# Merge gates stored raw, their sigmoids moved from the attention stage to the stage of the branches

## The chip, the cores and the metric

One Trainium2 chip, all 8 cores. Every core runs the same program on its own 64 of the 512 rows of the sequence (plus 2 rows before them, for the convolution: Q = 66), and no core talks to another. The metric is the device time of the slowest core in microseconds (us); lower is better.

In the rows of the profile the engines are PE (TensorE: matmuls; PEld its weight loads), ACT (ScalarE: activation functions and copies), DVE (VectorE), POOL (GpSimd, here an issuer of transfers) and SP (the sync engine, which issues the weight loads). An `ACT_TABLE_LOAD` is an instruction of ScalarE that the kernel's text does not have; the trace shows it ahead of some activations and counts it under their lines.

## The reference

One layer of a decoder on x of 512 rows and 2048 columns, in float32. What matters here is the merge of two attentions A and B by gates:

```
h = rms_norm(x)
(q_n, ..., q_f, k_f, v_f, f_l, m_a, m_b) = split(h @ w_in)
y_nsa = nsa_attention(...)        # compressed, selected and window branches, 8 heads
y_fox = fox_attention(...)        # forgetting attention, 8 heads
merged = sigmoid(m_a) * (y_nsa @ w_branch_nsa) + sigmoid(m_b) * (y_fox @ w_branch_fox)
x = x + merged @ w_out
x = x + (gelu(causal_dwconv(u)) * v) @ w_down,   [u, v] = rms_norm(x) @ w_up
return rms_norm(x)
```

The merge gates m_a and m_b have 2048 columns each.

## The kernel before, in words

Every weight matrix is streamed from HBM once. A chunk is 128x2048 (1 MiB) and is worked on in two halves of 1024 columns. Each half is split into a high and a low part so that three matmuls give a product of full precision: ScalarE copies the half into `w_hi` (`split_high`, L809; in the late stages `late_high`, L919), VectorE subtracts that from the half into `w_lo` (`split_low`, L1044; `late_low`, L1207), and TensorE multiplies (L435 to L437). A few buffers of the split are used in turn, 3 at first and 5 later, and a split waits until TensorE has used the one it overwrites.

The halves are worked on in one order that all engines share, the list `HALVES`. It has the early weights: keys, values, and "own", the 48 chunks that a core multiplies with its own 66 rows. Own chunks 0 to 15 give the queries, 16 to 31 gate m_a and 32 to 47 gate m_b; four chunks make one group of 512 columns, so there are four groups of queries (g = 0 to 3) and eight of gates (g = 4 to 11). When a group's last half is through TensorE, ScalarE takes it out of its bank two halves later, in `take` (L822): a sigmoid with the scale of the row, into `gate_m`, which is kept until the branches. The queries are taken the same way, with a copy (L820).

The first gate is taken before the attention stage. Then follow 32 steps of attention: for each of the 8 heads of A a compressed, a selected and a window step, and 8 forgetting steps for B. With each step go some halves of the early weights, four quarters of key halves at first, from the fifth step on two own halves. ScalarE's work in such a step is in this order: two `split_high`, a gate if one is due, the copy of the transposed probabilities (`pt_sb`, L893 or L895) and in some steps of a result (`y_hi`, L900), and the exponential of the step's logits (L904). VectorE does the last step's division, two `split_low`, and the logits (L1191), for which the exponential waits (L1197, L1199). In the forgetting steps VectorE also adds a mask to the next step's bias row (L1153). These rows are loaded by POOL (L1357) into three places in turn; each load waits until the place has been used and until the load before it has landed. By the order of `HALVES` gates 2 to 7 fall into steps 8, 12, 16, 20, 24 and 28 (selected, window, compressed, selected, window, forgetting); the eighth gate comes after the last exponential.

After that come the late weights (`LATE`): 8 chunks of branch A, 8 of branch B, 16 of the output projection, 132 of the feed-forward part. They go through a ring of 13 places of 1 MiB. SP issues their loads in order (L392): the first six between the loads of the early ring (L405), the next ones when the last scores, values and early halves are done, and from the fourteenth on when VectorE has split the half that used the place. `late_take` holds what engines do with results, four halves behind the split (`LAG`). Every two chunks of a branch complete 512 columns; VectorE multiplies them with the gate (L1219, which waits for the counter of all `take`s, `res_kept`), adds the two branches (L1222), and TensorE transposes the sum (L679).

The functions that the diff touches, and what calls them:

Of the kernel before, what the change touches and what calls it, by code (L numbers as in the profile page):

```python
# [23 lines left out]
Q = OWN + HALO  # L24
# [30 lines left out]
CHUNK, HALF, WIDE = 2048, 1024, 512  # L55
# [36 lines left out]
RESULTS = [(k_, i_) for k_, i_, h_ in HALVES if h_ == 1 and k_ == "own" and i_ % 4 == 3]  # L92
# [105 lines left out]
def build(nc, t_in):  # L198
    F32, F32R = mybir.dt.float32, mybir.dt.float32r
    ACT, ALU, AX = mybir.ActivationFunctionType, mybir.AluOpType, mybir.AxisListType  # L200
# [27 lines left out]
    gate_m = place("gate_m", [P, 2, D_MODEL])  # L228
# [21 lines left out]
    r_own = place("r_own", [P, 2])  # L250
# [60 lines left out]
    def sem(name):  # L311
        return ctx.enter_context(nc.semaphore(name))
# [15 lines left out]
    key_kept, val_kept_act, val_kept_dve, res_kept = (  # L328
        sem(n) for n in ("key_kept", "val_kept_act", "val_kept_dve", "res_kept"))
# [9 lines left out]
    pt_done, pt_kept, pv_done, yh_ok, y_ok = (sem(n) for n in ("pt_done", "pt_kept", "pv_done", "yh_ok", "y_ok"))  # L339

    late_hi, late_lo, late_used = sem("late_hi"), sem("late_lo"), sem("late_used")
    br_kept, merged_ok, tm_done, mh_ok, m_ok = (
        sem(n) for n in ("br_kept", "merged_ok", "tm_done", "mh_ok", "m_ok"))
    xt_in, gf_in = sem("xt_in"), sem("gf_in")
    x1_ok, sq1_ok, v1_ok, s1_ok, r1_ok, th_done, h2h_ok, h2_ok = (
        sem(n) for n in ("x1_ok", "sq1_ok", "v1_ok", "s1_ok", "r1_ok", "th_done", "h2h_ok", "h2_ok"))
# [13 lines left out]
    def res_bank(i):  # L360

        r = RES_OF["own", i | 3]
        return r, pb[RES_BANKS[r % 2]]

    def cmp_result(i):

        return pb[CMP_BANK][:, P * (i // 2):P * (i // 2) + 2 * GROUPS * N_CMP]
# [389 lines left out]
    def _(act):  # L757
        A = nc.scalar.activation
# [52 lines left out]
        def take(n):  # L811

            kind, i, _ = HALVES[n]
            if kind == "own" and i % 4 == 3:
                act.wait_ge(kv_used, ORD[n] + 1)
                g, src = i // 4, res_bank(i)[1]
                if g < 4:
                    if g >= 1:
                        act.wait_ge(tq_done, g)
                    A(q_tok[0:Q, :], src[0:Q, :], ACT.Copy, scale=r_own[0:Q, 1:2]).then_inc(res_kept, 1)  # L820
                else:
                    A(gate_m[0:Q, (g - 4) // 4, WIDE * (g % 4):WIDE * (g % 4) + WIDE], src[0:Q, :], ACT.Sigmoid, scale=r_own[0:Q, 0:1]).then_inc(res_kept, 1)  # L822
            elif kind == "cmp" and i % 2 == 1:
                act.wait_ge(raw_used, ORD[n] + 1)
                A(g_cmp[:, i // 2, :], cmp_result(i)[:, (i // 2) * GROUPS * N_CMP:(i // 2 + 1) * GROUPS * N_CMP], ACT.Gelu_apprx_tanh).then_inc(c1_ok, 1)
            elif kind == "val" and i % 4 == 3:
                act.wait_ge(kv_used, ORD[n] + 1)
                dst = val_view(i // 4)
                if i // 4 == 1:
                    act.wait_ge(raw_used, ORD[LAST_HALF["cmp", 3]] + 1)  # L830
                A(dst[0], pb[VAL_BANKS[0]][:], ACT.Copy, scale=r_tok[:, 0:1])
                A(dst[1], pb[VAL_BANKS[1]][:], ACT.Copy, scale=r_tok[:, 1:2]).then_inc(val_kept_act, 1)
# [88 lines left out]
        def late_take(n):  # L921

            kind, i, half = LATE_HALVES[n]
            if n in TURN_M:
                g = TURN_M[n]
                act.wait_ge(tm_done, g + 1)
                A(ho_hi[:, 4 * g:4 * g + 4, :].rearrange("p k q -> p (k q)"), pb[TURN_BANKS[g % 2]][:, 0:4 * Q], ACT.Copy).then_inc(mh_ok, 1)
            if n == LATE_END["u", i] and kind == "u" and i % 4 == 3:
                g = i // 4
                act.wait_ge(late_used, n + 1)  # L930
                if g >= 1:
                    act.wait_ge(tu_done, g)
                else:
                    act.wait_ge(v1_ok, 1)
                    A(rs[0:Q, 1:2], rs[0:Q, 0:1], ACT.Sqrt).then_inc(s1_ok, 1)
                    act.wait_ge(r1_ok, 1)
                A(u_sb[0:Q, :], pb[U_BANK][0:Q, :], ACT.Copy, scale=r_own[0:Q, 0:1]).then_inc(u_kept, 1)
            if n - 1 in TURN_U:
                g = TURN_U[n - 1]
                act.wait_ge(conv_ok, g + 1)  # L940
                if g >= 1:
                    act.wait_ge(a32_ok, g)
                A(gel[:], conv[:], ACT.Gelu_apprx_tanh).then_inc(gelu_ok, 1)
            if kind == "v" and i % 4 == 3 and half == 1:
                g = i // 4
                act.wait_ge(late_used, n + 1)
                if g >= 1:
                    act.wait_ge(tv_done, g)
                A(v_sb[0:OWN, :], pb[V_BANK][0:OWN, :], ACT.Copy, scale=r_own[0:OWN, 0:1]).then_inc(v_kept, 1)
            if n in TURN_V:  # L950
                g = TURN_V[n]
                act.wait_ge(a32_ok, g + 1)
                if g >= 2:
                    act.wait_ge(late_used, LATE_END["down", 4 * (g - 2) + 3] + 1)
                A(a_hi[:, g % 2], a32[:], ACT.Copy).then_inc(ah_ok, 1)
            if n == LATE_END["out", KT - 1]:
                norm_ffn()
# [19 lines left out]
        n, m = EARLY_HALVES, 0  # L977
        for a in range(N_STEPS):
# [3 lines left out]
            n, m = to, late_made(a)  # L982
            attend(a)
        take(len(HALVES) - 1)
        n = m
# [17 lines left out]
    def _(dve):  # L1003
# [206 lines left out]
        def late_take(n):  # L1210

            kind, i, half = LATE_HALVES[n]
            if kind in ("bra", "brb") and i % 2 == 1 and half == 1:

                g, m = i // 2, int(kind == "brb")
                src, c = pb[KEY_BANKS[(g + 4 * m) % 2]][0:Q, :], slice(WIDE * g, WIDE * g + WIDE)
                dve.wait_ge(res_kept, len(RESULTS))
                dve.wait_ge(late_used, n + 1)
                V.tensor_tensor(gate_m[0:Q, m, c], src, gate_m[0:Q, m, c], ALU.mult).then_inc(br_kept, 1)  # L1219
                if m:  # L1220
                    dve.wait_ge(br_kept, 4 + g + 1)
                    V.tensor_tensor(gate_m[0:Q, 1, c], gate_m[0:Q, 0, c], gate_m[0:Q, 1, c], ALU.add).then_inc(merged_ok, 1)  # L1222
            if n in TURN_M:
                g = TURN_M[n]
                dve.wait_ge(mh_ok, g + 1)
                d = slice(4 * g, 4 * g + 4)
                V.tensor_tensor(ho_lo[:, d, :].rearrange("p k q -> p (k q)"), pb[TURN_BANKS[g % 2]][:, 0:4 * Q],
                                ho_hi[:, d, :].rearrange("p k q -> p (k q)").bitcast(F32), ALU.subtract).then_inc(m_ok, 1)
            if (kind, i, half) == ("u", 3, 1):
                root_ffn()  # L1230
            if n in TURN_U:

                g = TURN_U[n]
                dve.wait_ge(tu_done, g + 1)
                if g >= 1:
                    dve.wait_ge(gelu_ok, g)
                for w in (2, 1, 0):
                    for c in range(4):
                        f = 4 * g + c
                        u = pb[TURN_BANKS[0]][:, c * Q + 2 - w:c * Q + 2 - w + OWN]  # L1240
                        tap = cols[:, C_CW[w] + f:C_CW[w] + f + 1]
                        if w == 2:
                            last = V.tensor_scalar(conv[:, c, :], u, tap, cols[:, C_CB + f:C_CB + f + 1], ALU.mult, ALU.add)
                        else:
                            last = V.scalar_tensor_tensor(conv[:, c, :], u, tap, conv[:, c, :], ALU.mult, ALU.add)
                    if w:
                        link(last)
                last.then_inc(conv_ok, 1)
            if n in TURN_V:

                g = TURN_V[n]
                dve.wait_ge(tv_done, g + 1)
                dve.wait_ge(gelu_ok, g + 1)
                if g >= 1:
                    dve.wait_ge(a_ok, g)
                V.tensor_tensor(a32[:].rearrange("p f q -> p (f q)"), gel[:].rearrange("p f q -> p (f q)"), pb[TURN_BANKS[1]][:, 0:4 * OWN],
                                ALU.mult).then_inc(a32_ok, 1)
            if n - 1 in TURN_V:
                g = TURN_V[n - 1]
                dve.wait_ge(ah_ok, g + 1)  # L1260
                V.tensor_tensor(a_lo[:, g % 2], a32[:], a_hi[:, g % 2].bitcast(F32), ALU.subtract).then_inc(a_ok, 1)
            if n == LATE_END["out", KT - 1]:
                norm_ffn(n)
# [29 lines left out]
        n, m = EARLY_HALVES, 0  # L1293
        for a in range(N_STEPS):
# [4 lines left out]
            n, m = to, late_made(a)  # L1299
            logits(a)  # L1300

        n = m
# [11 lines left out]
        for b in range(4):  # L1314
            c = slice(WIDE * b, WIDE * b + WIDE)
# [5 lines left out]
        for b in range(4):  # L1321
            c = slice(WIDE * b, WIDE * b + WIDE)
# [148 lines left out]
```

## Time and profile before

| | |
|---|---|
| time, median of 3 runs | 1124.01 us (1121.08 to 1134.08) |
| the profiled execution | 1116.49 us |
| its span on the slowest core | 1114.7 us |
| spans of the eight cores | 1097.3 to 1114.7 us |
| PE, DVE, ACT busy | 1043.7, 713.9, 618.6 us |
| moved by transfers | 270.79 MB |

The rows further down come from the profiled execution, on the slowest core (core 0) unless another is named; times within it count from the start of its span. A row of a timeline begins with the start and the length of an instruction, and ends, in brackets, with the idle time of its engine before it and what ended that. A busy TensorE is not TensorE at its peak, since matmuls overlap. The rest of the 1116.49 us lies around the span.

### The profile page before, as it was taken

To read this page: it belongs to the slowest core of one execution; us is meant where nothing else is said; L and a number is where in the kernel's file an instruction comes from. 1 tells how busy PE (TensorE), PEld (TensorE's weight loads), DVE (VectorE), ACT (ScalarE), POOL (GpSimd) and SP (SyncE) were. 2 spreads that over 40 slices of the span, in tenths; PEclk is the share of its full clock that TensorE was granted. 3 is DMA by queue.
4 is the path that set the end of the run, shared out by engine and by line. 5 is a ranking of instruction groups with operands and counts; after the bars stand their busy time and mean duration, and the time that the engine had idled before them with its cause. 6 is when DMAs were issued, how large, how long until landed. Compare 5 with 4: busy or idle time off the path is not lost.

```text
span 1114.7 us, 12367 instructions; the slowest of 8 cores (1097.3 to 1114.7 us)
## 1 busy us (share of the span) xinstructions
PE 1043.7 (94%) x4644; PEld 690.0 (62%) x4644; DVE 713.9 (64%) x976; ACT 618.6 (55%) x772; POOL 15.4 (1%) x32
## 2 busy tenths in 40 slices
PE   4889999999999999999998999889999999999995
PEld 3667877777777777655555665555555555555553
DVE  2551332343433323476787899789999988888886
ACT  3731422333333222377777777777777777667664
POOL 1100000000000000000000000000000000000000
PEclk9989999999999999899998999899999999999998
DMA  8831545555466322498897899999999999999992
GB/s 264 235 138 38 168 149 170 150 157 170 127 178 163 114 95 100 134 319 288 261 256 255 267 340 315 348 350 326 349 345 334 342 346 337 338 345 341 334 348 86
DMA packets 50455, 270.79 MB, mean 243 GB/s; under 512 B 6263, under 2 KB 6519, under 8 KB 28185
## 3 DMA queue, kind: packets, MB, share of 16 engines
q1 hardware_dynamic: 46976, 256.40, 70.2%
q10 hardware_dynamic: 1805, 9.68, 2.8%
q0 software_dynamic: 1616, 3.94, 1.5%
q8 instruction: 37, 0.61, 0.2%
q14 instruction: 21, 0.17, 0.1%
HBM read 269.43 MB, written 0.56 MB: 242 GB/s over the span
## 4 chain that ended last, share of the span: by engine, by line
PE 58%; DMA 21%; DVE 10%; ACT 7%; issue 3%; ACTq 0%; SPq 0%; DVEq 0%
DMA ring<-in_w_up_v 15%; PE bank L435 14%; PE bank L436 13%; PE bank L437 13%; PE bank L503 4%; PE bank L505 4%; PE bank L504 4%; DVE w_lo L1044 4%; DVE w_lo L1207 3%; DMA x<-in_x_all 3%; ACT w_hi L809 3%; PE bank L466 2%; DMA ring<-in_w_own 2%; ACT w_hi L919 1%; DMA xt<-in_x_rows 1%
## 5 line engine op out<-in xcount | busy, mean ns | idle before, releaser
L1207 DVE TENSOR_TENSOR w_lo<-ring,w_hi 128x1024 fp32r<-128x1024 f32 x328 | 384.5, 1221 | 54.6 <-ACT w_hi L919 53.3
L919 ACT ACTIVATE w_hi<-ring 128x1024 fp32r<-128x1024 f32 x328 | 332.8, 1053 | 66.0 <-PE bank L437 30.9
L1044 DVE TENSOR_TENSOR w_lo<-ring,w_hi 128x1024 fp32r<-128x1024 f32 x152 | 183.2, 1223 | 224.3 <-ACT w_hi L809 224.1
L809 ACT ACTIVATE w_hi<-ring 128x1024 fp32r<-128x1024 f32 x152 | 156.9, 1052 | 224.1 <-PE bank L437 74.8
L435 PE MATMUL bank<-w_hi,ho_hi 128*66 128x512 f32 (+1 forms) x608 | 252.3, 415 | 8.3 <-DVE w_lo L1044 4.0
L436 PE MATMUL bank<-w_lo,ho_hi 128*66 128x512 f32 (+1 forms) x608 | 241.7, 398 | 0.0
L437 PE MATMUL bank<-w_hi,ho_lo 128*66 128x512 f32 (+1 forms) x608 | 241.2, 397 | 0.0
L435 PE MATMUL bank<-h_hi,w_hi 128*128 128x512 f32 x256 | 106.7, 417 | 24.9 <-DVE h_lo L1039 14.7
L435 PEld LDWEIGHTS bank<-w_hi,ho_hi 128*66 128x66 f32 (+1 forms) x608 | 83.6, 138 | 71.2 <-issue 8.4
L437 PEld LDWEIGHTS bank<-w_hi,ho_lo 128*66 128x66 f32 (+1 forms) x608 | 83.6, 137 | 58.8 <-issue 1.7
L436 PEld LDWEIGHTS bank<-w_lo,ho_hi 128*66 128x66 f32 (+1 forms) x608 | 83.6, 137 | 56.7 <-issue 7.1
L436 PE MATMUL bank<-h_lo,w_hi 128*128 128x512 f32 x256 | 103.4, 404 | 0.0
L437 PE MATMUL bank<-h_hi,w_lo 128*128 128x512 f32 x256 | 103.4, 404 | 0.0
L503 PE MATMUL bank<-w_hi,h_hi 128*128 128x512 f32 x192 | 76.3, 397 | 3.4 <-DVE w_lo L1044 1.8
L435 PE MATMUL bank<-w_hi,a_hi 128*64 128x512 f32 x176 | 71.4, 406 | 7.8 <-DVE w_lo L1207 7.8
L505 PE MATMUL bank<-w_hi,h_lo 128*128 128x512 f32 x192 | 75.8, 395 | 0.0
L504 PE MATMUL bank<-w_lo,h_hi 128*128 128x512 f32 x192 | 75.7, 394 | 0.0
L435 PEld LDWEIGHTS bank<-h_hi,w_hi 128*128 128x128 f32 x256 | 49.7, 194 | 39.9 <-issue 17.5
L436 PE MATMUL bank<-w_lo,a_hi 128*64 128x512 f32 x176 | 70.6, 401 | 0.0
L437 PE MATMUL bank<-w_hi,a_lo 128*64 128x512 f32 x176 | 70.1, 398 | 0.0
L437 PEld LDWEIGHTS bank<-h_hi,w_lo 128*128 128x128 f32 x256 | 49.6, 194 | 12.0
L436 PEld LDWEIGHTS bank<-h_lo,w_hi 128*128 128x128 f32 x256 | 49.8, 195 | 11.5 <-issue 0.5
(200 smaller groups left out, 853.7 us busy)
## 6 DMA issues: line engine op xcount, KB each, us to landing
ring<-in_w_own SPq DMA_DIRECT2D x96, 512.0 KB, 5.7
ring<-in_w_up_u SPq DMA_DIRECT2D x44, 1024.0 KB, 29.8
ring<-in_w_up_v SPq DMA_DIRECT2D x44, 1024.0 KB, 31.2
ring<-in_w_down SPq DMA_DIRECT2D x44, 1024.0 KB, 32.0
ring<-in_w_key SPq DMA_DIRECT2D x32, 512.0 KB, 4.4
ring<-in_w_out SPq DMA_DIRECT2D x16, 1024.0 KB, 18.8
ring<-in_w_val SPq DMA_DIRECT2D x24, 512.0 KB, 4.8
ring<-in_w_bra SPq DMA_DIRECT2D x8, 1024.0 KB, 10.5
```

Of the source, the lines that this page charges most:

```text
L435: mm(dst, l_hi, r_hi, start=first, stop=False)
L436: mm(dst, l_hi, r_lo, start=False, stop=False)
L437: return mm(dst, l_lo, r_hi, start=False, stop=final)
L466: last = mm(cmp_result(i).rearrange("p (g c) -> p g c", g=2 * GROUPS), ring1[slot][:, k * P:k * P + P], tok[:, :, part:part + N_CMP, j], s ...
L503: mm(bank[:], h_hi[:, kk, tk], w_hi[b][:, w], start=kk == 0, stop=False)
L504: mm(bank[:], h_hi[:, kk, tk], w_lo[b][:, w], start=False, stop=False)
L505: last = mm(bank[:], h_lo[:, kk, tk], w_hi[b][:, w], start=False, stop=kk == KT - 1)
L809: A(w_hi[b][:], ring1[slot][:], ACT.Copy).then_inc(kv_hi, 1)
L919: A(w_hi[b][:], ring2[slot][:, HALF * (n % 2):HALF * (n % 2) + HALF], ACT.Copy).then_inc(late_hi, 1)
L1044: V.tensor_tensor(w_lo[b][:], ring1[ring1_slot(n)[0]][:], w_hi[b][:].bitcast(F32), ALU.subtract).then_inc(kv_lo, 1)
L1207: V.tensor_tensor(w_lo[b][:], ring2[slot][:, HALF * (n % 2):HALF * (n % 2) + HALF], w_hi[b][:].bitcast(F32), ALU.subtract).then_inc(late_l ...
```

## The change

The eight evictions of gates in `take` become copies with the same scale, and the sigmoid is computed in place in `late_take` on ScalarE: at the first half of every even chunk of a branch, so once for each of the eight groups, before the other work of that place. A new counter, `sig_ok`, is raised by each sigmoid, and VectorE's product waits for the sigmoid of its own group in place of the counter of all `take`s.

```
@@ take, on ScalarE
                 else:
-                    A(gate_m[0:Q, (g - 4) // 4, WIDE * (g % 4):WIDE * (g % 4) + WIDE], src[0:Q, :], ACT.Sigmoid, scale=r_own[0:Q, 0:1]).then_inc(res_kept, 1)
+                    A(gate_m[0:Q, (g - 4) // 4, WIDE * (g % 4):WIDE * (g % 4) + WIDE], src[0:Q, :], ACT.Copy, scale=r_own[0:Q, 0:1]).then_inc(res_kept, 1)
...
@@ late_take, on ScalarE
             kind, i, half = LATE_HALVES[n]
+            if kind in ("bra", "brb") and i % 2 == 0 and half == 0:
+
+                m, c = int(kind == "brb"), slice(WIDE * (i // 2), WIDE * (i // 2) + WIDE)
+                A(gate_m[0:Q, m, c], gate_m[0:Q, m, c], ACT.Sigmoid).then_inc(sig_ok, 1)
             if n in TURN_M:
...
@@ late_take, on VectorE
-                dve.wait_ge(res_kept, len(RESULTS))
+                dve.wait_ge(sig_ok, 4 * m + g + 1)
                 dve.wait_ge(late_used, n + 1)
                 V.tensor_tensor(gate_m[0:Q, m, c], src, gate_m[0:Q, m, c], ALU.mult).then_inc(br_kept, 1)
```

## Rows read from the trace of the kernel before

**Rows 1.** The page's chain that ended last: shares of the span by engine.

```profile
PE 58%; DMA 21%; DVE 10%; ACT 7%; issue 3%; ACTq 0%; SPq 0%; DVEq 0%
```

**Rows 2.** Busy time by stretch: PE, PEld, DVE, ACT, POOL, then PEclk, DMA share, GB/s.

```profile
480.00:600.00 120.00, 111.22 (x559) 67.68 (x559) 91.79 (x187) 88.49 (x147) 5.78 (x11) 0.99 0.90 279
620.00:670.00 50.00, 50.00 (x230) 29.95 (x229) 48.95 (x51) 38.77 (x40) 1.06 (x2) 1.00 1.00 329
670.00:1080.00 410.00, 395.13 (x1731) 228.41 (x1730) 358.07 (x451) 298.83 (x340) 0.00 (x0) 0.98 1.00 340
```

**Rows 3.** Waits of SP, 480 to 600 us: total, times, longest.

```profile
SPq L405 <- DVE w_lo L1044: 86.9, 40, 4.9
```

**Rows 4.** ACT by line: count, total us and mean ns, idle us before.

```profile
L822 ACT ACT_TABLE_LOAD x8 | 10.3, 1283 | 0.1
...
L904 ACT ACT_TABLE_LOAD x7 | 9.0, 1283 | 0.1
...
L822 ACT ACTIVATE gate_m<-bank,r_own 66x512 f32<-66x512 f32 x8 | 5.5, 684 | 0.1
...
L820 ACT ACTIVATE q_tok<-bank,r_own 66x512 f32<-66x512 f32 x4 | 2.7, 680 | 0.3 <-PE bank L437 0.3
...
L969 ACT ACTIVATE sq<-x 66x512 f32<-66x512 f32 x4 | 2.5, 636 | 0.1
```

**Rows 5.** Timeline of ACT: start, length, instruction, idle time before it and its releaser.

```profile
369.59 1.06 ACT L809 ACTIVATE w_hi<-ring 128x1024 fp32r<-128x1024 f32 x1 [5.15 <-PE bank L437]
...
483.65 0.72 ACT L904 ACTIVATE p_sb<-p_sb,st 66x512 f32<-66x512 f32 x1
...
488.64 0.72 ACT L904 ACTIVATE p_sb<-p_sb,st 66x512 f32<-66x512 f32 x1 [2.00 <-DVE st L1199]
...
493.12 0.32 ACT L904 ACTIVATE p_sb<-p_sb,st 66x31 f32<-66x31 f32 x1 [1.05 <-DVE st L1197]
...
496.30 0.22 ACT L893 ACTIVATE pt_sb<-bank 31x66 f32<-31x66 f32 x1 [0.86 <-PE bank L621]
...
497.70 0.72 ACT L904 ACTIVATE p_sb<-p_sb,st 66x512 f32<-66x512 f32 x1 [0.26 <-DVE st L1199]
...
504.01 0.72 ACT L904 ACTIVATE p_sb<-p_sb,st 66x512 f32<-66x512 f32 x1
...
518.05 0.72 ACT L904 ACTIVATE p_sb<-p_sb,st 66x512 f32<-66x512 f32 x1 [1.84 <-DVE st L1199]
...
524.35 0.32 ACT L904 ACTIVATE p_sb<-p_sb,st 66x31 f32<-66x31 f32 x1
...
538.40 0.32 ACT L904 ACTIVATE p_sb<-p_sb,st 66x31 f32<-66x31 f32 x1 [1.50 <-DVE st L1197]
...
544.22 0.72 ACT L904 ACTIVATE p_sb<-p_sb,st 66x512 f32<-66x512 f32 x1
...
579.52 0.72 ACT L904 ACTIVATE p_sb<-p_sb,st 66x512 f32<-66x512 f32 x1 [1.60 <-DVE st L1199]
...
585.92 0.72 ACT L904 ACTIVATE p_sb<-p_sb,st 66x512 f32<-66x512 f32 x1
```

**Rows 6.** Timeline of PE after the last exponential.

```profile
607.42 0.70 PE L624 MATMUL bank<-ident,p_sb 66*128 66x66 f32 x4 [3.46 <-DVE p_sb L1172]
```

**Rows 7.** Timelines of POOL and DVE: bias rows of the forgetting steps.

```profile
563.33 0.53 POOL L1357 DMA_DIRECT2D bias<-after_dram  x1 [13.52 <-DVE st L1191]
...
595.43 0.53 POOL L1357 DMA_DIRECT2D bias<-after_dram  x1 [7.75 <-DMA bias<-after_dram]
...
600.75 0.68 DVE L1153 TENSOR_TENSOR bias<-bias,mask 66x512 f32<-66x512 f32 x1
```

**Rows 8.** Landing times of the bias rows, 540 to 612 us.

```profile
DMA to landing us min/median/max: 3.4/5.8/7.8
```

**Rows 9.** Timeline of DVE on core 5: its last bias row.

```profile
600.15 0.69 DVE L1153 TENSOR_TENSOR bias<-bias,mask 66x512 f32<-66x512 f32 x1 [0.84 <-DMA bias<-after_dram]
```

**Rows 10.** Timeline of ACT in the branch stage; the row repeats at each split.

```profile
623.88 1.06 ACT L919 ACTIVATE w_hi<-ring 128x1024 fp32r<-128x1024 f32 x1 [0.33 <-PE bank L437]
```

More of the change, by code:

```diff
@@ L341, in build @@
     late_hi, late_lo, late_used = sem("late_hi"), sem("late_lo"), sem("late_used")
-    br_kept, merged_ok, tm_done, mh_ok, m_ok = (
-        sem(n) for n in ("br_kept", "merged_ok", "tm_done", "mh_ok", "m_ok"))
+    sig_ok, br_kept, merged_ok, tm_done, mh_ok, m_ok = (
+        sem(n) for n in ("sig_ok", "br_kept", "merged_ok", "tm_done", "mh_ok", "m_ok"))
     xt_in, gf_in = sem("xt_in"), sem("gf_in")
@@ L821, in take @@
                 else:
-                    A(gate_m[0:Q, (g - 4) // 4, WIDE * (g % 4):WIDE * (g % 4) + WIDE], src[0:Q, :], ACT.Sigmoid, scale=r_own[0:Q, 0:1]).then_inc(res_kept, 1)
+                    A(gate_m[0:Q, (g - 4) // 4, WIDE * (g % 4):WIDE * (g % 4) + WIDE], src[0:Q, :], ACT.Copy, scale=r_own[0:Q, 0:1]).then_inc(res_kept, 1)
             elif kind == "cmp" and i % 2 == 1:
@@ L923, in late_take @@
             kind, i, half = LATE_HALVES[n]
+            if kind in ("bra", "brb") and i % 2 == 0 and half == 0:
+                m, c = int(kind == "brb"), slice(WIDE * (i // 2), WIDE * (i // 2) + WIDE)
+                A(gate_m[0:Q, m, c], gate_m[0:Q, m, c], ACT.Sigmoid).then_inc(sig_ok, 1)
             if n in TURN_M:
@@ L1216, in late_take @@
                 src, c = pb[KEY_BANKS[(g + 4 * m) % 2]][0:Q, :], slice(WIDE * g, WIDE * g + WIDE)
-                dve.wait_ge(res_kept, len(RESULTS))
+                dve.wait_ge(sig_ok, 4 * m + g + 1)
                 dve.wait_ge(late_used, n + 1)
```

## The prediction

> **What bounds the kernel now.** I read the chain of waits first. It gives TensorE 58%, transfers 21%, VectorE 10% and ScalarE 7% of the span [rows 1]: the average of stages with different limits, so the next view is the busy time by stretch. From 620 to 1080 us the DMA engines are fully busy (share 1.00 in both stretches) at 329 to 340 GB/s [rows 2]. There the stream of late weights sets the pace, whatever the engines do, and the end lies where that stream ends. When it can start is set by the attention stage: its loads wait for the last scores, the last values and the last halves of the early ring.
>
> In the attention stage from 480 to 600 us no engine is full: DMA share 0.90, ScalarE 88.49 and VectorE 91.79 of 120 us [rows 2]. The sync queue spends 86.9 of these 120 us waiting for VectorE to free a slot [rows 3], so it issues each load as soon as there is room. What paces this stretch is seen in ScalarE's timeline [rows 5]: a step runs exponential, two high splits, then VectorE's two low splits and the next logits, then the next exponential, which waits for VectorE. This loop across two engines takes the same time in each step of a kind. Start to start, 483.65 to 488.64 is 4.99 us (into a window step), 488.64 to 493.12 is 4.48 (into a compressed step), 493.12 to 497.70 is 4.58 (into a selected step).
>
> **The steps with a gate.** Eight gate evictions each bring a table load, and seven of the exponentials bring one back: 8 and 7 loads of 1283 ns [rows 4]. Two loads and an eviction of 684 ns stand between the splits and the exponential, so the exponential is late by what doesn't fit ScalarE's idle time. Six gates (the second to the seventh) lie in the loop. Into a window step: 497.70 to 504.01 is 6.31, so 6.31 - 4.99 = 1.32 us. Into a compressed step: 518.05 to 524.35 is 6.30, so 6.30 - 4.48 = 1.82. Into a selected step: 538.40 to 544.22 is 5.82, so 5.82 - 4.58 = 1.24. Into a forgetting step: 579.52 to 585.92 is 6.40, against the 4.99 of the window step 1.41 [rows 5]. By the order of the steps there are two gates ahead of window, two ahead of selected, one ahead of compressed, one ahead of forgetting steps: 2 x 1.32 + 2 x 1.24 + 1.82 + 1.41 = 8.35 us.
>
> **What the change removes.** Copies need no load: between the splits, which are copies, and the exponentials there is none without a gate. So all 8 loads of the gates go from this stage, and of the 7 back only the first stays (the tables still change ahead of the first exponential): 14 loads of 15, 18.0 us of ScalarE's time, of which 8.35 us lay on the loop. What takes their place is a copy of the same shape from the same banks. The query evictions are that form: 680 ns against 684 [rows 4]. Is it hidden? Ahead of a window exponential ScalarE idles 2.00 us, ahead of a compressed one 1.05; 0.68 fits. Ahead of a selected one it idles 0.26, but 0.86 just before, waiting for the transposes [rows 5], and the copy falls into that wait. If it did not, 0.42 us would stay in each of two steps. I take none.
>
> **The two outer gates.** The first one's loads stand where ScalarE waits for TensorE: 5.15 us idle before the second split that follows [rows 5]. The last gate comes after the last exponential. There TensorE has already waited 3.46 us for the last probabilities, until 607.42 [rows 6], and goes on with work in its own order. I take nothing for both; at most a load of 1.28 us each, 2.6 together.
>
> **The gate ahead of the forgetting steps** is not all gained. In these steps each bias row is loaded by POOL, one after the other: a row is issued only when the one before has landed. On this core such loads take 3.4 to 7.8 us [rows 8]. The last row is issued at 595.43 and VectorE reads it, without a wait, at 600.75, so it took at most 5.32 [rows 7]; on core 5 VectorE waited 0.84 us for the same row [rows 9]. Its reading moves 1.41 us towards the load. With a landing of 3.4 us there is still room of 1.92 and all is gained; with 5.32 the row holds the step and nothing is. I take the middle, 0.7. Sum for the attention stage: 8.35 - 0.7 = 7.65 us.
>
> **What it adds.** Eight sigmoids in place, 66x512 in SBUF, and one table load ahead of the first. The nearest row is the square of that shape, 636 ns [rows 4]; in series 8 x 0.64 + 1.28 = 6.4 us of ScalarE, about 613 to 665 us. Each stands two places behind the split that it follows in the queue, once in four halves. Behind it on ScalarE are the high splits, for which VectorE's low splits wait, and for these TensorE and the slots of the ring. In this stage ScalarE idles 0.33 us ahead of each split, waiting for TensorE [rows 10]: 1.3 us in four halves against 0.64. The first group, 1.9 us, is made up over six halves; the buffers are five deep. VectorE has almost no room (48.95 of 50 us busy), so some of it may reach the low splits, but from 620 us on the transfers are already at share 1.00 [rows 2], and late slots cost only when the queue runs dry. VectorE's new wait, for its sigmoid, ends early: the sigmoid is issued three halves ahead of the product. Bounds of this term: 0 and 6.4 us; I take 0, since every row of the stretch shows the transfers full. If that cover went, slots freed late would show as a share below 1.00 between 620 and 660 us.
>
> A rule speaks against this term: the rows show a load of 1283 ns with 0.1 us of idle time ahead of eight evictions behind them [rows 4]. The Trainium skill ("ScalarE: Activation LUTs", section "What ACT_TABLE_LOAD costs") puts a drain of about 1.38 us on top of each load. By that the added switch would cost 2.66 us and, were it on the path, the gain would be 1.4 us smaller than by the load alone; the trace shows no such drain.
>
> **Sum.** The attention stage ends 7.65 us earlier, the late stream starts as much earlier and is as long as before. The profiled execution took 1116.49 us (span 1114.7); it would take 1108.8. The median of the runs is 1124.01, 7.5 above that execution; I keep that offset: 1124.01 - 7.65 = **1116.4 us**, 0.7% less.
>
> **Rivals.**
> *All of it counts (chance 0.20).* The rows land in time and both outer loads were on the path: 8.35 + 2.56 = 10.9 us, 1113.1. For it: the steps are that regular. Against it: the waits of TensorE at the outer gates have other causes.
> *The transfers hold the attention stage (0.12).* At share 0.90 the engines have 12 of 120 us free; after it 0.90 x 120 / 111.65 = 0.97. If the early ring's loads land too late, ScalarE waits for them in place of the tables, and the gain is 0: 1124.0. Against it: 279 x 120 / 111.65 = 300 GB/s, under the 329 to 340 of the later stretches, and the sync queue waits for slots [rows 2, 3]. The same time would come if loads stayed in the program where copies now stand.
> *The bias rows turn the sign (0.06).* Denser transfers slow the rows of the forgetting steps. From the issue of the third at 563.33 to the reading of the last at 600.75 are 37.42 us for six loads in series [rows 7]; after the change there are 37.42 - 1.41 = 36.0. If all six took the largest landing seen, 7.8 us [rows 8], they would need 46.8, VectorE would wait 10.8 us, and the kernel would be 10.8 - 8.35 = 2.4 us slower: 1126.4. It decides from (36.0 + 8.35) / 6 = 7.4 us a row; the median here is 5.8, which speaks against it.
> *The forecast (0.62).* Gain between 5.5 and 9.5 us by the terms in doubt.
>
> **Range and chances.** Low 1109: the whole 10.9 us and about 4 us of scatter between runs (the lowest is 2.9 under the median). High 1125: the case without a gain and its scatter. About 1% (11.2 us) is what a measurement can tell from no change. Faster by more: half of the first rival, some 0.10, and a twentieth of the forecast by scatter, 0.04, together 0.14. Slower by more: the last rival grown fivefold or a dry queue in the branch stage, at most 0.05. Within 1%: 0.81.
>
> **What would show it.** ScalarE's table loads: none at the gates, one ahead of the first exponential, one ahead of the first sigmoid. Exponentials 4.5 to 5.0 us apart at all six gates. The last exponential about 7.65 us earlier counted from the first; DMA share still 1.00 from 620 us less that. It is wrong if ScalarE shows waits for the early ring, if VectorE's waits for bias rows grow by more than a microsecond, or if the stretch from the last exponential to the end gets longer.

## The result, and the profile after

The changed kernel took 1120.59 us, the median of 21 runs (1115.6 to 1164.17), against 1126.31 of 21 runs of the kernel before on the same chip. The ratio is 0.994, with a 95% interval of 0.9913 to 0.9968: 6.7 us less on 1124.01 us, between 3.6 and 9.8. Two more measurements of the same kernel gave 0.9947 (0.9909 to 0.9985) and 0.9949 (0.9913 to 0.9985). In some runs the cores of one pair or die have a lower clock; a median called undisturbed below is over the runs without that. The profile shown is of the first of the two repeats, after_again, which took 1111.29 us with a span of 1109.5 on core 0, against 1116.49 and 1114.7 in the one before.

ScalarE by line and form, changed kernel: count, total us and mean ns, then idle us before.

```profile
L822 ACT ACTIVATE gate_m<-bank,r_own 66x512 f32<-66x512 f32 x8 | 5.4, 670 | 0.2 <-PE bank L437 0.2
L927 ACT ACTIVATE gate_m<-gate_m 66x512 f32<-66x512 f32 x8 | 4.9, 617 | 0.0
...
L904 ACT ACT_TABLE_LOAD x1 | 1.3, 1283 | 0.0
L927 ACT ACT_TABLE_LOAD x1 | 1.3, 1283 | 0.0
```

The 15 loads of [rows 4] are two: one ahead of the first exponential, one ahead of the first sigmoid. The gate is now a copy of 670 ns, the sigmoid stands apart with 617 ns.

Timeline of ScalarE on core 0, the exponentials around three gates and in the forgetting steps; the bracket is the idle time before and what ended it.

```profile
496.65 0.72 ACT L904 ACTIVATE p_sb<-p_sb,st 66x512 f32<-66x512 f32 x1 [0.94 <-DVE st L1203]
...
499.27 0.66 ACT L822 ACTIVATE gate_m<-bank,r_own 66x512 f32<-66x512 f32 x1
...
501.63 0.72 ACT L904 ACTIVATE p_sb<-p_sb,st 66x512 f32<-66x512 f32 x1 [1.42 <-DVE st L1203]
...
515.68 0.72 ACT L904 ACTIVATE p_sb<-p_sb,st 66x512 f32<-66x512 f32 x1 [1.82 <-DVE st L1203]
...
520.17 0.32 ACT L904 ACTIVATE p_sb<-p_sb,st 66x31 f32<-66x31 f32 x1 [0.93 <-DVE st L1201]
...
572.79 0.72 ACT L904 ACTIVATE p_sb<-p_sb,st 66x512 f32<-66x512 f32 x1 [1.60 <-DVE st L1203]
...
577.77 0.72 ACT L904 ACTIVATE p_sb<-p_sb,st 66x512 f32<-66x512 f32 x1 [1.31 <-DVE st L1203]
584.51 0.72 ACT L904 ACTIVATE p_sb<-p_sb,st 66x512 f32<-66x512 f32 x1 [1.40 <-DVE st L1203]
591.85 0.72 ACT L904 ACTIVATE p_sb<-p_sb,st 66x512 f32<-66x512 f32 x1 [1.40 <-DVE st L1203]
```

These answer to [rows 5]. With a gate between them, 496.65 to 501.63 is 4.98 us (6.31 before), 515.68 to 520.17 is 4.49 (6.30), 572.79 to 577.77 is 4.98 (6.40): a step with a gate now takes what a step without one takes, and ScalarE waits for VectorE again. But the last two intervals have no gate in them and are 6.74 and 7.34 us, where 4.99 is the rule. What is late there is seen on the other two engines.

Timelines of VectorE (the mask added to the next bias row) and of POOL (the load of a row), same core.

```profile
580.00 0.69 DVE L1157 TENSOR_TENSOR bias<-bias,mask 66x512 f32<-66x512 f32 x1 [2.26 <-DMA bias<-after_dram]
587.34 0.69 DVE L1157 TENSOR_TENSOR bias<-bias,mask 66x512 f32<-66x512 f32 x1 [2.87 <-DMA bias<-after_dram]
...
597.60 0.69 DVE L1157 TENSOR_TENSOR bias<-bias,mask 66x512 f32<-66x512 f32 x1 [0.80 <-DMA bias<-after_dram]
```

```profile
557.91 0.53 POOL L1361 DMA_DIRECT2D bias<-after_dram  x1 [13.53 <-DVE st L1195]
565.73 0.53 POOL L1361 DMA_DIRECT2D bias<-after_dram  x1 [7.29 <-DMA bias<-after_dram]
573.32 0.53 POOL L1361 DMA_DIRECT2D bias<-after_dram  x1 [7.06 <-DMA bias<-after_dram]
580.50 0.53 POOL L1361 DMA_DIRECT2D bias<-after_dram  x1 [6.66 <-DMA bias<-after_dram]
```

VectorE's waits on core 0 from 480 to 625 us: total, times, longest. Then the landing times of the rows, 530 to 600 us.

```profile
DVE st L1174 <- ACT p_sb L904: 10.2, 14, 0.9
DVE bias L1157 <- DMA bias<-after_dram: 6.2, 4, 2.9
```

```profile
DMA to landing us min/median/max: 4.3/6.7/7.3
```

Each row's issue follows the landing of the one before, and VectorE now stands waiting for rows: 6.2 us on core 0, 4.6 in the mean of the eight cores, against 0.8 before (none on core 0). The series that took from 563.33 to 600.75, 37.42 us, in [rows 7] takes from 557.91 to 597.60, 39.69. A part of what the gates gave was taken back here; core 0 is among the cores that lost most.

Busy time by stretch on core 0, columns as in [rows 2].

```profile
475.00:595.00 120.00, 111.84 (x571) 68.61 (x572) 94.72 (x194) 76.62 (x139) 5.78 (x11) 1.00 0.91 288
615.00:665.00 50.00, 50.00 (x230) 30.02 (x229) 48.83 (x51) 41.33 (x47) 1.06 (x2) 1.00 1.00 329
665.00:1075.00 410.00, 394.11 (x1734) 228.02 (x1733) 358.52 (x452) 298.80 (x340) 0.00 (x0) 0.99 1.00 339
```

In the attention stretch ScalarE has 76.62 us of work instead of 88.49, and the transfers move 288 GB/s instead of 279. In the branch stage the transfers are at share 1.00 as before, with the sigmoids in it (41.33 us of ScalarE's time instead of 38.77).

In the means of the eight cores, the time from the first to the last exponential was 212.05 us (216.85 before; 210.69 in the profile of after_third and 209.58 in that of no_sigmoid, whose attention stage is the changed kernel's, further down), the time from there to the end 506.35 (504.83 before), and the first exponential came at 384.4 us (386.21).

### The profile page after: what moved, and what is told of

It reads as the page before. It is cut to its first block, busy times and chain, and to the rows that moved or that the text cites. A ratio compares the mean times of both kernels' runs of the same rounds, so it can differ in the third digit from the quotient of the medians.

```text
span 1132.1 us, 12362 instructions; the slowest of 8 cores (1097.5 to 1132.1 us)
## 1 busy us (share of the span) xinstructions
PE 1054.5 (93%) x4644; PEld 701.4 (62%) x4644; DVE 714.0 (63%) x976; ACT 605.1 (53%) x767; POOL 15.4 (1%) x32
## 4 chain that ended last, share of the span: by engine, by line
PE 58%; DMA 26%; DVE 9%; ACT 4%; issue 2%; ACTq 0%; SPq 0%; DVEq 0%; POOLq 0%
DMA ring<-in_w_up_v 18%; PE bank L435 14%; PE bank L437 13%; PE bank L436 13%; PE bank L503 4%; PE bank L505 4%; PE bank L504 4%; DVE w_lo L1211 3%; DMA bias<-after_dram 3%; DVE w_lo L1048 3%; PE bank L466 2%; DMA x<-in_x_all 2%; ACT w_hi L809 2%; DMA ring<-in_w_own 1%; DMA ring<-in_w_key 1%
## 5 line engine op out<-in xcount | busy, mean ns | idle before, releaser
L503 PE MATMUL bank<-w_hi,h_hi 128*128 128x512 f32 x192 | 80.1, 417 | 3.3 <-issue 1.9
L504 PE MATMUL bank<-w_lo,h_hi 128*128 128x512 f32 x192 | 79.7, 415 | 0.0
L505 PE MATMUL bank<-w_hi,h_lo 128*128 128x512 f32 x192 | 79.7, 415 | 0.0
```

What stands on the lines that cost most here:

```text
L503: mm(bank[:], h_hi[:, kk, tk], w_hi[b][:, w], start=kk == 0, stop=False)
L504: mm(bank[:], h_hi[:, kk, tk], w_lo[b][:, w], start=False, stop=False)
L505: last = mm(bank[:], h_lo[:, kk, tk], w_hi[b][:, w], start=False, stop=kk == KT - 1)
```

## Experiments

Below, "attention" is the time from the first to the last exponential and "tail" that from there to the end of the core, both as means of the eight cores of one profile. "Bias wait" is VectorE's wait for bias rows, per core. Ratios are to the kernel before, with 95% intervals.

**after_again: the changed kernel a second time.** No edit.

> The changed kernel once more, for a profile that can be laid beside that of before. First to last exponential (mean of the eight cores) is 216.9 us before. Theory (the table loads lay on the loop, the bias rows take part of it back, the sigmoids are hidden): gate steps 4.5 to 5.0 us, VectorE waits some 5 us per core for bias rows of the forgetting steps, first to last exponential about 211 us, from the last exponential to the end as before (504.8 us in the mean). Rival (the sigmoids cost time in the branch stage): the last exponential to the end is 3 to 6 us longer than before.

0.9947 (0.9909 to 0.9985); undisturbed median 1111.46 against 1117.8 of the kernel before. Its profile is the one above.

**rows_free: POOL's rows no longer wait for one another.** On the changed kernel each of the three places gets its own counter, so that POOL needn't wait for the last landing before it issues the next row.

```diff
+    row_in = [sem(f"row_in{b}") for b in range(ROWS)]
...
-            dve.wait_ge(bias_in, 16 * (i - ROWS + 2))
+            dve.wait_ge(row_in[i % ROWS], 16 * (i // ROWS))
...
-            pool.wait_ge(bias_in, 16 * (i - ROWS + 1))
...
-            pool.dma_start(row, source).then_inc(bias_in, 16)
+            pool.dma_start(row, source).then_inc(row_in[i % ROWS], 16)
```

> The changed kernel, with a counter for each of the three places of the bias rows, so that POOL issues a row as soon as its place is used, without waiting for the landing of the row before. Theory (the loads in series hold the forgetting steps): VectorE's waits for bias rows fall from about 5 us per core to under 0.5, first to last exponential from about 211 to about 207.5 us, and the time is 3 to 4 us less than that of the changed kernel (ratio to before about 0.991). Rival (the transfer engines are full in this stretch): rows land later the more of them are out, ScalarE or VectorE wait as long as now, first to last exponential stays at 210 or more and the time at that of the changed kernel.

0.9929 (0.9892 to 0.9966), undisturbed median 1109.21. Attention 207.47, tail 506.09, bias wait 0 on all cores. POOL and VectorE on core 1, the slowest:

```profile
558.89 0.53 POOL L1361 DMA_DIRECT2D bias<-after_dram  x1 [13.53 <-DVE st L1196]
563.88 0.53 POOL L1361 DMA_DIRECT2D bias<-after_dram  x1 [4.46 <-DVE st L1196]
568.86 0.53 POOL L1361 DMA_DIRECT2D bias<-after_dram  x1 [4.46 <-DVE st L1196]
...
593.59 0.68 DVE L1158 TENSOR_TENSOR bias<-bias,mask 66x512 f32<-66x512 f32 x1
```

```profile
DMA to landing us min/median/max: 4.7/5.9/8.2
```

On this core a row still takes 5.9 us in the median, but the issue follows the step (4.98 us apart), and the landing is covered. Over all cores the last six rows landed in 6.6 us in the mean, against 5.9 in after_again: later, as the rival had it, but VectorE waited for none of them. From the issue at 558.89 to the last reading at 593.59 are 34.70 us without a wait: that is what the loop alone needs for the stretch in which the six loads in series took 39.69.

**loads_back: the table loads return.** On the changed kernel a sigmoid of one column, into a tile of its own, follows each gate's copy.

```diff
+    tiny = place("tiny", [P, 8])
...
+                    A(tiny[0:Q, g - 4:g - 3], r_own[0:Q, 0:1], ACT.Sigmoid)
```

> The changed kernel with a sigmoid of one column into a spare tile right behind each gate's copy: it brings the two table loads at each gate back, and 0.2 us of work, while the evictions stay copies and the sigmoids of the gates stay in the branch stage. Theory (it is the loads alone): 8 and 7 loads as before, gate steps 5.8 to 6.6 us, first to last exponential 216 to 218 us, the time that of before or up to 1 us more. Rival (the gain comes from the evictions or from the new place of the sigmoids): gate steps 4.5 to 5.3 us and the time of the changed kernel.

1.0027 (0.9992 to 1.0062): the gain is gone. Attention 218.5, bias wait 0.8 again, steps with a gate 6.18 to 6.50 us on core 0. One of them on core 3, ScalarE:

```profile
499.79 0.72 ACT L906 ACTIVATE p_sb<-p_sb,st 66x512 f32<-66x512 f32 x1 [0.89 <-DVE st L1205]
...
502.41 0.67 ACT L823 ACTIVATE gate_m<-bank,r_own 66x512 f32<-66x512 f32 x1
503.10 1.28 ACT L824 ACT_TABLE_LOAD   x1
504.39 0.20 ACT L824 ACTIVATE tiny<-r_own 66x1 f32<-66x1 f32 x1
504.50 0.37 ACT L897 ACTIVATE pt_sb<-bank 128x264 f32<-128x264 f32 x1
504.89 1.28 ACT L906 ACT_TABLE_LOAD   x1
506.19 0.72 ACT L906 ACTIVATE p_sb<-p_sb,st 66x512 f32<-66x512 f32 x1
```

The loads alone, with 0.20 us of work behind the first of each pair, bring the step back to 6.40 us. Against rows_free on the same chip the attention stage is 11.0 us longer and the undisturbed median 12.0 higher (1121.2). About 2.3 of these lie ahead of the attention stage (first exponential at 387.77 against 385.5); outer_loads and outer_loads_end ask whether the place of the new tile has to do with it.

**no_sigmoid: the eight sigmoids left out.** The kernel multiplies the branches with the raw gates: what the added part costs.

```diff
-            if kind in ("bra", "brb") and i % 2 == 0 and half == 0:
-
-                m, c = int(kind == "brb"), slice(WIDE * (i // 2), WIDE * (i // 2) + WIDE)
-                A(gate_m[0:Q, m, c], gate_m[0:Q, m, c], ACT.Sigmoid).then_inc(sig_ok, 1)
...
-                dve.wait_ge(sig_ok, 4 * m + g + 1)
+                dve.wait_ge(res_kept, len(RESULTS))
```

> The changed kernel without the eight sigmoids of the merge gates (left out of the computation; VectorE's products wait for the counter of before). Theory (the sigmoids and their load are hidden under the transfers): the time and the stretch from the last exponential to the end are those of the changed kernel within 1 us. Rival (they are on the path): up to 6.4 us less.

0.9948 (0.9913 to 0.9984), undisturbed median 1112.03 against 1111.46 of after_again beside it: nothing is gained. Its tail of 505.81 is within 0.6 us of 506.35.

**before_rows_free: the same freed rows in the kernel before.** The edit of rows_free, on the kernel before.

> The kernel before with the counters of the free rows alone (gates as before, sigmoids at the evictions). Theory (the rows in series cost the kernel before almost nothing, since the gates' loads made its steps slow enough for them): VectorE's waits for bias rows go from 0.8 us per core to 0, first to last exponential stays at 216 to 217 us, ratio to before 0.998 to 1.001. Rival (the rows are a cost of their own, whatever the gates do): 3 to 4 us less, as in the changed kernel.

0.999 (0.9946 to 1.0033); attention 215.68, bias wait 0. The series of rows cost at most 1.2 us of attention there (216.85 to 215.68). With rows freed in both kernels the difference of the attention stages is that of the gates alone: 215.68 - 207.47 = 8.2 us, and 8.3 with the 207.33 of rows_free_2.

**copy_twice: each gate copied twice**, on rows_free. Is the copy hidden, and with how much room?

```diff
+                    link(A(gate_m[0:Q, (g - 4) // 4, WIDE * (g % 4):WIDE * (g % 4) + WIDE], src[0:Q, :], ACT.Copy, scale=r_own[0:Q, 0:1]))
```

> The changed kernel with free bias rows, with each gate's eviction made twice, one after the other (0.7 us more of ScalarE per gate). First to last exponential is 207.5 us with one copy. Theory (an eviction without table loads lies in ScalarE's idle time): into window, selected and forgetting steps 1.6 to 2.0 us are idle, so nothing is added; into the compressed step up to 0.3; first to last exponential 207.5 to 208.5 us. Rival (the loop has no room left): 0.7 us for each of the six gates, 211 to 212 us.

0.9942 (0.9908 to 0.9976); attention 207.63, and the six steps stay at 4.57, 4.98, 4.49, 4.58, 4.98 and 4.98 us on core 0. ScalarE on core 7:

```profile
500.29 0.67 ACT L823 ACTIVATE gate_m<-bank,r_own 66x512 f32<-66x512 f32 x1
500.99 0.69 ACT L824 ACTIVATE gate_m<-bank,r_own 66x512 f32<-66x512 f32 x1
501.58 0.38 ACT L897 ACTIVATE pt_sb<-bank 128x264 f32<-128x264 f32 x1
502.65 0.72 ACT L906 ACTIVATE p_sb<-p_sb,st 66x512 f32<-66x512 f32 x1 [0.70 <-DVE st L1205]
```

With two copies the exponential still waits 0.70 us for VectorE. The 1.42 us of the step with one copy have become 0.70, and nothing else.

**sig_thrice: two more passes over the gate ahead of each sigmoid**, on rows_free.

```diff
+                link(A(gate_m[0:Q, m, c], gate_m[0:Q, m, c], ACT.Copy))
+                link(A(gate_m[0:Q, m, c], gate_m[0:Q, m, c], ACT.Copy))
                 A(gate_m[0:Q, m, c], gate_m[0:Q, m, c], ACT.Sigmoid).then_inc(sig_ok, 1)
```

> The changed kernel with free bias rows, with two copies in place ahead of each sigmoid (some 1.3 us more of ScalarE per group, 10 us in the branch stage). Theory (the transfers set the pace from the branches on): the high splits fall behind and VectorE waits for them, some 4 us in all up to 665 us, but the transfer engines stay at share 0.99 or more and the stretch from the last exponential to the end stays at 506 us, within 1. Rival (ScalarE and VectorE are the pace of the branch stage): 4 to 10 us longer to the end, and slower by that.

0.9941 (0.9918 to 0.9964), undisturbed median 1108.97; tail 506.38. Busy time on core 1, then VectorE's first wait from 600 to 670 us:

```profile
612.00:662.00 50.00, 49.81 (x228) 29.84 (x227) 47.61 (x51) 46.99 (x60) 1.06 (x2) 1.00 1.00 328
```

```profile
DVE w_lo L1214 <- ACT w_hi L920: 6.5, 8, 2.8
```

ScalarE is nearly full (46.99 of 50 us) and holds VectorE up for 6.5 us, but the transfers stay at share 1.00, and neither the tail nor the time grows.

**outer_loads and outer_loads_2: loads at the first and the last gate alone**, on rows_free, twice.

```diff
+    tiny = place("tiny", [P, 8])
...
+                    if g in (4, 11):
+                        A(tiny[0:Q, g - 4:g - 3], r_own[0:Q, 0:1], ACT.Sigmoid)
```

> The changed kernel with free bias rows, with a sigmoid of one column behind the first and the last gate's copy only: the table loads come back at the two gates outside the loop of the exponentials. Theory (both lay under waits of TensorE that have other causes): first to last exponential 207.5, from the last exponential to the end 506, time that of the kernel with free rows within 0.5 us. Rival (they were on the path too): 1.3 to 2.6 us longer.

> The kernel with the table loads back at the first and the last gate alone, again. Theory (they cost nothing, and the earlier time was one of runs with a slower pair of cores): within 1 us of the kernel with free rows beside it, no wait or stretch of the trace longer by more than 0.1 us. Rival (they are on the path): 2 us or more above it again.

1.0003 (0.9972 to 1.0035), undisturbed median 1111.78 of only 5 of its 12 runs; then 0.9949 (0.9921 to 0.9978), undisturbed 1112.28. Attention is unchanged (207.54 and 207.17), but the first exponential stands at 388.07 and 387.75 us, 2.3 to 2.6 us later than in rows_free. Against rows_free_2 (384.71), measured beside outer_loads_2, it is 3.0 us. Two loads of 1.28 us would fit, but only one of the two lies ahead of that exponential, and the new tile had moved every buffer placed behind it by 32 bytes. So the tile had to be moved. (The load at the last gate takes the place of the one ahead of the first sigmoid of the branch stage, which is gone here.)

**rows_free_2** and **after_third**: rows_free and the changed kernel once more, beside outer_loads_2.

> The changed kernel with free bias rows again, on the same chip as the two kernels beside it. Theory: first to last exponential 207.5 us, ratio to before 0.991 to 0.993, 2 to 4 us under the changed kernel as it is.

> The changed kernel as it is, beside the one with free rows. Theory: waits for bias rows of 4 to 5 us per core, first to last exponential 211 to 212 us, ratio to before 0.994 to 0.996.

rows_free_2: 0.9919 (0.989 to 0.9948), undisturbed 1110.16, attention 207.33, bias wait 0. after_third: 0.9949 (0.9913 to 0.9985), undisturbed 1112.8 against 1117.1 of the kernel before; attention 210.69, bias wait 3.75, between 0 and 9.0 by core.

**outer_loads_end: as outer_loads, the tile behind all others.** No buffer moves.

```diff
     ring1 = [place(f"ring1_{b}", [P, HALF]) for b in range(RING1)]
+    tiny = place("tiny", [P, 8])
```

> The kernel with the table loads back at the first and the last gate, with the spare column's tile behind the early ring instead of ahead of the split buffers, which the two earlier kernels with such a tile had moved by 32 bytes. Theory (the loads cost nothing and the shift of the buffers made the stretch ahead of the gates longer: 105.2 to 105.5 us from the compressed branch's gelu to the first value eviction, against 102.9 to 104.3 without such a tile): that stretch is back at 104 us or less, time within 1 us of the kernel with free rows (undisturbed median 1109.2 and 1110.2 us). Rival (the loads themselves cost it): 2 us or more above, as twice before.

0.992 (0.9887 to 0.9952), undisturbed 1108.81; attention 207.55, first exponential at 385.59. The stretch from the first gelu of the compressed keys to the first value eviction took 104.44 us, over the 104 that had been set as the line, so this detail missed. Nor does that stretch tell the kernels apart: with the tile ahead it is 105.04 and 105.33 us in the two profiles of outer_loads, but 104.07 in that of loads_back; without the tile it is 102.89 and 103.89 in the two of rows_free. The time is that of rows_free all the same: the two outer loads cost nothing that shows. The three profiles with the tile ahead have their first exponential at 387.75 to 388.07 us, the ten others used here at 383.98 to 386.21. That fits an effect of the place of the tiles, but only one run moved the tile, the cores of one profile differ by some 12 us in this time, and no mechanism was found: the cause is not shown.

## Why the prediction was right, and which term was not

**The sign and the size of the whole held**: 7.65 us forecast, 6.7 measured (3.6 to 9.8), and the 1120.59 us lie in the range. That interval can't tell 7.65 from 4.8, so the sum is no proof of its terms. The two repeats put the gain at 5.9 and 5.7 us, and the terms as measured below come to 8.3 us less 2.1 to 3.0. By these the forecast was some 2 us too high, and that it lies as close as it does to the first measurement is in part luck. The terms were tested one at a time.

**Six gates, 8.35 us: right.** With the rows freed on both sides it is 8.2 to 8.3 us, and each step with a gate has the length of its kind without one. The Trainium skill ("ScalarE: Activation LUTs", section "What ACT_TABLE_LOAD costs") puts a drain of about 1.38 us on top of each load. These rows don't agree: in loads_back the copy ahead of the load ends at 503.08, the load starts at 503.10 and takes 1.28 us, and the next activation starts at 504.39, 0.01 us behind it. The measurement decides: 1283 ns are the price here.

**The copy in the loop, 0: right**, with room for a second one (copy_twice). **The two outer gates, 0: right** (outer_loads_end).

**The bias rows, a loss of 0.7 with bounds of 0 and 1.41: this term was mis-sized.** Attention gained 4.8 us in the profile shown, 6.2 in that of after_third and 7.3 in that of no_sigmoid, so 3.6, 2.2 and 1.1 us of the 8.35 are missing; the stretch of the rows, taken by itself below, lost 3.0, 2.4 and 2.1. The prediction had written that it is wrong if VectorE's waits for rows grow by more than a microsecond; they grew from 0.8 to 4.6, 3.75 and 3.1 us a core. Two things were overlooked, and the trace of before had both.

First, it weighed only the reading of the last row, moved by the one gate ahead of the forgetting steps. But the loads are a series, and the stretch from the issue of the third row to the reading of the last holds two gates, the sixth and the seventh. VectorE's readings in the kernel before, core 0:

```profile
563.15 0.69 DVE L1153 TENSOR_TENSOR bias<-bias,mask 66x512 f32<-66x512 f32 x1
569.44 0.68 DVE L1153 TENSOR_TENSOR bias<-bias,mask 66x512 f32<-66x512 f32 x1
574.42 0.68 DVE L1153 TENSOR_TENSOR bias<-bias,mask 66x512 f32<-66x512 f32 x1
...
584.39 0.68 DVE L1153 TENSOR_TENSOR bias<-bias,mask 66x512 f32<-66x512 f32 x1
590.79 0.68 DVE L1153 TENSOR_TENSOR bias<-bias,mask 66x512 f32<-66x512 f32 x1
```

563.15 to 569.44 is 6.29 us and 584.39 to 590.79 is 6.40, where the others are 4.98. The stretch shrinks by 1.31 + 1.42 = 2.73 us, not by 1.41: 37.42 - 2.73 = 34.7, not the 36.0 of the rival, and 34.70 is what rows_free measured.

Second, the price of a row in series is its landing and the next issue, 0.53 us more than the landing alone. From 563.33 to 595.43 are five rows, 6.42 us each [rows 7], and the trace has the last one landing 4.8 us after its issue: 36.9 us, with 0.5 to spare in the 37.42. So at unchanged landings the series would have held the loop by 36.9 - 34.7 = 2.2 us on this core, and the bound of 1.41 was no bound.

The means of the eight cores say the same. From the issue of the third row to the landing of the last the series took 37.0 us before, and 37.9, 37.2 and 37.2 in after_again, after_third and no_sigmoid; one of its rows landed in 5.73 us before, and in 5.89, 5.77 and 5.77. The loop alone needs 34.7, so 2.3 us of the loss are the series as it was, and only 0.2 to 1.0 come from later landings. To the reading of the last row the stretch took 38.0 us before and 38.3, 37.6 and 37.3 after: of the 2.73 us that the two gates gave, 3.0, 2.4 and 2.1 were lost. The 39.69 us shown for core 0, whose rows landed in 6.7 us in the median instead of 5.8, are in part the scatter of one core: in the same profile core 3 had no wait at all and took 34.7.

So half of the third rival came true, without turning the sign: its six rows did become the limit. That denser transfers slow the rows, its other half, isn't shown by landings that hardly changed (the share was 0.91 against 0.90 on core 0); and its price of 10.8 us would have needed 7.8 us for every row.

**The sigmoids, 0 with bounds of 0 and 6.4: right.** Leaving them out gave nothing (no_sigmoid), and tripling the passes cost nothing (sig_thrice); the stream at share 1.00 covers them with much to spare. VectorE's late splits, which the prediction had named as the way to a loss, did come in sig_thrice (6.5 us of waiting) and were swallowed.

**Carried to the end one to one: right within the scatter.** From loads_back to rows_free, 11.0 us of attention and 2.3 ahead of it stand against 12.0 at the end. In the profile shown, the 4.8 us of attention and a first exponential 1.8 us earlier, less a tail 1.5 longer, make the 5.1 by which the spans are shorter in the mean. These three add up by definition, and the 1.8 lie within the scatter of the first exponential (384.1 us in before_rows_free), so this sum tests nothing; loads_back against rows_free does. The prediction counted a longer tail as a sign against it. It was 1.5 us longer, but 505.8 without the sigmoids too and 505.3 in before_rows_free, and the cores of one profile differ by 7 to 9 us; what this 1.5 is wasn't found. ScalarE's wait for the early ring, the other sign, was 0.3 us on core 0 from 480 us on. Ahead of that ScalarE does wait for it, but it did so before as well, which the prediction had not read: 3.8 us a core over the attention stage before, 4.4 in the profile shown, 3.8 in that of after_third.

**A version that beats both.** Freed rows are worth little in the kernel before (0.999) and something here: rows_free has 0.9929 and 0.9919 against the 0.994, 0.9947 and 0.9949 of the changed kernel, and its undisturbed medians are 2.3 and 2.6 us lower in the same comparisons. The intervals overlap; the bias waits, gone on all cores, do not.

## What to carry to other kernels

When a step of a loop gets shorter, list every chain that runs beside the loop at a pace of its own, and add up that chain over the whole stretch in which it is tied to the loop, with all the edits that fall into the stretch, instead of looking at its last link. A counter that makes each load wait for the landing of the last costs little while the loop is slower than the chain (here at most 1.2 us, in before_rows_free), and becomes the next limit as soon as it isn't; one counter per buffer takes it away. And a function that needs another table is best placed where its neighbours use the same one, or where transfers set the pace.

## What the runs showed of the hardware beyond that

The last six loads of rows (one row into 66 partitions) landed in 2.6 to 11.0 us on the cores of before, after_again and after_third, although each moves the same. Where each issue waits for the landing before it, that scatter is on the path; where it doesn't (rows_free), it was hidden on all cores, though the mean landing was 6.6 us instead of 5.9.

In the three runs with a spare tile of 32 bytes per partition ahead of the split buffers the first exponential came at 387.75 to 388.07 us, in the ten without it at 383.98 to 386.21. Whether the tile's place is the cause isn't shown, but an experiment that adds a tile is easier to read with the tile behind all others.
